# Shift and scale accumulated in the experts' column order, and the gate row broadcast placed later

**Trace summary.** How to read it: one execution, slowest core, us unless ns; L and a number is a source line. 1 busy time by engine, 2 the same in 40 slices (tenths; PEclk the granted TensorE clock), 3 DMA queues, 4 the chain that set the end, 5 groups by cost and what they waited for, 6 DMA issues and landing times.

```text
span 1856.5 us, 26120 instructions
## 1 busy us (share of the span) xinstructions
PE 1763.9 (95%) x10306; PEld 1016.1 (55%) x10306; DVE 899.4 (48%) x1087; ACT 393.7 (21%) x477; POOL 0.9 (0%) x5
## 2 busy tenths in 40 slices
PE   1979999999999999999999999999999999999996
PEld 1868747786777677687444444444444443434342
DVE  5876766866757644457432333333233332323334
ACT  3010014432322333334211101111011111101011
POOL 0000000000000000000000000000000000000000
PEclk8989999989989999999999999999999999999998
DMA  9996597779868945355699999999999999999995
GB/s 374 386 387 257 191 378 291 295 274 351 303 249 317 339 151 212 148 189 237 247 422 422 422 422 422 422 422 422 423 421 422 422 422 422 422 423 421 422 422 237
DMA packets 137004, 641.92 MB, mean 346 GB/s; under 512 B 8578, under 2 KB 8706, under 8 KB 76674
## 3 DMA queue, kind: packets, MB, share of 16 engines
q1 hardware_dynamic: 136256, 637.08, 86.2%
q10 hardware_dynamic: 562, 2.55, 0.4%
q0 software_dynamic: 144, 1.70, 0.2%
HBM read 639.20 MB, written 2.10 MB: 345 GB/s over the span
## 4 chain that ended last, share of the span: by engine, by line
PE 68%; DMA 24%; DVE 6%; ACT 1%; issue 1%; SPq 0%; DVEq 0%; ACTq 0%
DMA ring<-in_exp_w 19%; PE ps L925 16%; PE ps L889 6%; PE ps L658 5%; PE ps L659 5%; PE ps L660 5%; PE ps L628 5%; DVE r_m L1296 4%; PE ps L912 3%; PE ps L867 3%; PE ps L571 3%; PE ps L584 3%; DMA ring<-in_branch_w 2%; DMA ring<-in_ada_w 2%; PE ps L753 2%; PE ps L754 2%
## 5 line engine op out<-in xcount | busy, mean ns | idle before, releaser
L925 PE MATMUL ps<-ring 128*64 128x512 f32 x2048 | 464.8, 596 | 5.8 <-DMA ring<-in_exp_w 5.8
L925 PEld LDWEIGHTS ps<-ring 128*64 128x64 f32 x2048 | 143.1, 137 | 291.7 <-issue 291.7
L1664 DVE TENSOR_TENSOR r_h<-r_h,ps 128x1024 f32<-128x1024 f32 x124 | 145.8, 1218 | 205.8 <-PE ps L912 205.8
L659 PE MATMUL ps<-g_lo,h_hi 128*128 128x512 f32 x512 | 201.7, 394 | 0.0
L1637 DVE TENSOR_TENSOR r_c<-ps,scale 128x512 f32<-128x512 f32 x65 | 44.7, 688 | 292.6 <-PE ps L867 291.7
L1209 ACT ACTIVATE r_m<-ps 128x512 f32<-128x512 f32 x32 | 19.1, 597 | 697.7 <-PE ps L925 697.7
L658 PE MATMUL ps<-mix_hi,h_hi 128*128 128x512 f32 x384 | 157.9, 411 | 0.0
L1095 ACT ACTIVATE mix_hi<-ring 128x1024 fp32r<-128x1024 f32 x96 | 101.7, 1062 | 261.1 <-PE ps L660 261.1
L1403 DVE TENSOR_TENSOR g_lo<-ring,mix_hi 128x1024 fp32r<-128x1024 f32 x96 | 117.5, 1225 | 77.7 <-ACT mix_hi L1095 76.9
L660 PE MATMUL ps<-mix_hi,h_lo 128*128 128x512 f32 x384 | 151.6, 395 | 0.0
L867 PEld LDWEIGHTS ps<-r_c,xparts 128*128 128x128 bf16 x3120 | 108.8, 118 | 50.9 <-issue 49.5
(11 more groups left out here) (267 smaller groups left out, 1745.8 us busy)
## 6 DMA issues: line engine op xcount, KB each, us to landing
ring<-in_exp_w SPq DMA_DIRECT2D x320, 1024.0 KB, 20.2
ring<-in_w_in SPq DMA_DIRECT2D x40, 2048.0 KB, 10.1
r_b<-in_exp_w SPq DMA_DIRECT2D x64, 1024.0 KB, 22.1
ring<-in_ada_w SPq DMA_DIRECT2D x24, 2048.0 KB, 18.7
ring<-in_ada_w SPq DMA_DIRECT2D x48, 1024.0 KB, 5.1
ring<-in_w_o SPq DMA_DIRECT2D x8, 2048.0 KB, 7.7
ring<-in_w_in SPq DMA_DIRECT2D x12, 1024.0 KB, 14.9
ring<-in_branch_w SPq DMA_DIRECT2D x6, 2048.0 KB, 9.7
```

Of the source, the lines that this page charges most:

```text
L659: mm(ps[:, b + t, :], h, lo[:, cols], start=False, stop=False)
L925: last = mm(ps[m * NWIN:(m + 1) * NWIN, 2, :], xe[:, k, :], chunk(2 * c + m)[:, kk * F:(kk + 1) * F], start=(k == 0), stop=(k == KT - 1))
L1664: V.tensor_tensor(x1n, x1n, ps[:, (6, 4)[b]:(6, 4)[b] + 2, :].rearrange("p b n -> p (b n)"), ALU.add).then_inc(added, 1)
```

**Timings so far.**

| | before |
|---|---|
| median of 3 runs | 1859.7 us (1859.21 to 1860.25) |
| the profiled execution's own time | 1858.33 us |
| its span | 1856.5 us |
| granted TensorE clock, mean | 0.981 |
| busy share of TensorE / VectorE / ScalarE | 95% / 48% / 21% |
| chain that ended last | PE 68%, DMA 24%, DVE 6%, ACT 1%, issue 1% |
| gate products (L659), mean of one | 394 ns |
| `ada_one` (L1394) | x45, 105.5 us busy |

**Task.**

```python
mod = c @ ada_w[l] + ada_b[l]                       # (1, 2048) @ (2048, 6*2048)
sh1, sc1, gt1, sh2, sc2, gt2 = jnp.split(mod, 6, axis=-1)
h = modulate(rmsnorm(x, norm1_g[l]), sh1, sc1)
u = h @ w_in[l]
...
merged = (gates[:, :, 0] * y_a + gates[:, :, 1] * y_b
          + gates[:, :, 2] * y_c + gates[:, :, 3] * y_d)
x = x + gt1[:, None, :] * (merged @ w_o[l])
h2 = modulate(rmsnorm(x, norm2_g[l]), sh2, sc2)
x = x + gt2[:, None, :] * hier_moe(h2, ...)         # top 2 of 8 experts in the best of 4 groups
return rmsnorm(x, final_g)
```

**Patch.** Three edits. VectorE reads the tile of `ada_w` for SH2 and SC2 with a step of four columns and writes `acc` contiguously in the order `(j m)`; GT2 stays as it was. TensorE takes contiguous 128-column pieces of `acc`. The four `second_rest` of the second token tile are issued ahead of the GT2 row's broadcast and not behind it.

```diff
-            acc_k = acc.rearrange("p (c q j) -> p c j q", c=4, j=4)
...
                 for k in range(KT):
-                    part = acc[:, k * P:(k + 1) * P] if SH2 + g == GT2 else acc_k[:, k // 4, k % 4, :]
-                    last = mm(ps[:, 6, k:k + 1], part, ones[:, 0:1], start=True, stop=True)
+                    o = k * P if SH2 + g == GT2 else k % 4 * MIX + k // 4 * P
+                    last = mm(ps[:, 6, k:k + 1], acc[:, o:o + P], ones[:, 0:1], start=True, stop=True)
                 last.then_inc(summed, 1)
...
             for b in range(2):
                 pe.wait_ge(lo_ready, b + 1)
                 first_rest(1, 2 + b, 4 + b)
+            for b in range(4):
+                second_rest(1, b, 2 + b)
             pe.wait_ge(diag2_ready, 1)
             pe.wait_ge(lo_ready, 4)
...
             last.then_inc(gt2_row, 1)
-            for b in range(4):
-                second_rest(1, b, 2 + b)
-
...
-                w = slot(ADA)[:, k % 2 * D:(k % 2 + 1) * D]
+                w, total = slot(ADA)[:, k % 2 * D:(k % 2 + 1) * D], acc
+                if SH2 + g != GT2:
+                    w = w.rearrange("p (m j) -> p j m", j=4)
+                    total = acc.rearrange("p (j m) -> p j m", j=4)
                 if k == 0:
-                    ins = V.tensor_scalar(acc, w, ccol[:, k:k + 1], None, ALU.mult)
+                    ins = V.tensor_scalar(total, w, ccol[:, k:k + 1], None, ALU.mult)
                 else:
-                    ins = V.scalar_tensor_tensor(out=acc, in0=w, scalar=ccol[:, k:k + 1], in1=acc, op0=ALU.mult,
+                    ins = V.scalar_tensor_tensor(out=total, in0=w, scalar=ccol[:, k:k + 1], in1=total, op0=ALU.mult,
                                                  op1=ALU.add)
```

**Predicted.** TensorE was taken as the bound where the change acts, VectorE close behind. 1859.7 us less a gain of 12 plus a price of 13 to 25 gives 1861 to 1873, likeliest 1867 us; range 1854 to 1877 us.

**Outcome.** Slower: a run takes 0.84% more time than it did.

| | before | after |
|---|---|---|
| median | 1859.45 us (4 runs) | 1874.93 us (4 runs, 1873.51 to 1875.46) |
| ratio, 95% interval | 1 | 1.0084 [1.0072, 1.0097] |
| span of the profiled execution | 1856.5 us | 1873.3 us |
| granted TensorE clock, mean | 0.981 | 0.976 |

The change makes the kernel 15.5 us slower (0.84%, clear of the noise); about 7 us were forecast (1859.7 to 1867 us). In the spans the two profiles differ by 16.8 us.

What follows compares the result with a forecast made beforehand.

Steps and rivals of the forecast that it cites:

- An accumulation of 3.8 to 4.4 us, read off a stepped reduction: VectorE's accumulation with the 16-byte step: 3.8 to 4.4 us expected in place of 2.345 us, from a stepped reduction's time.
- The first sum 13 to 23 us later: First gate group: 15 slower accumulations and the opening multiplication, less idle time absorbed, start the first sum 13 to 23 us later.
- The opening multiplication: VectorE's multiplication opening the first gate group: claimed to add about 2 us with the stepped read.
- VectorE's idle time: First gate group: 14.5 us idle behind ScalarE and 4 us elsewhere, claimed to absorb about 11 us of the price.
- No clock back at the first sum: At the first sum TensorE, idle ahead of it, was claimed to get no clock back; no size given.
- A gain of 12 us: Two contiguous sums 7.9 us, clock in the second group about 3 us, moved broadcast 1.2 us; together 12 us.
- The 3 us of clock behind the second sum: Second group: products at half the full clock behind the long sum cost about 3 us, counted as gain.
- The moved broadcast: Row's broadcast moved behind the last corrections, where TensorE idles 1.30 us: claimed to gain 1.2 us.
- The second group hides the price, 0 to 2 us: Second gate group: branch products (block 30.2 us, VectorE needs 29.5) hide nearly all the stepped read's price; 0 to 2 us added.
- The forecast price, 13 to 25 us: VectorE's stepped weight reads in both gate groups: claimed to add 13 to 25 us in all.

**Why the prediction named the right main cause and missed the size.**

The kernel became 15.5 us slower (1859.45 to 1874.93 us). The main cause is VectorE's read of the `ada_w` tiles with a step of 16 bytes: one accumulation takes 3.91 us in place of 2.345 us. With the columns laid out beforehand, and all else of the change kept, it takes 2.344 us and the kernel 1854.12 us; the step alone costs 1.17%, 21.8 us, and the rest of the change gains 6.1 us. The forecast was 1867 us: a gain of 12 us and a price of about 19 us. Two steps of it failed, the size of the gain and the claim that the second gate group hides its price.

- *An accumulation of 3.8 to 4.4 us, read off a stepped reduction.* Right, 3.91 us. The prediction's 1.8 and 1.04 ns an element are not what the two rows give by division (1189 / 576 = 2.06 and 759 / 576 = 1.32 ns), but the difference is the same, 0.75 ns. The accumulation pays 0.76 ns an element more ((3908 - 2344) / 2048), though the reduction's step is 256 bytes. An 8-byte step costs nothing (2344 ns). The Trainium skill says on the page "Advanced Engine Details and Errata", section "SBUF Cachelines", that a line has 16 bytes and that at least two accesses must hit one for full speed. By that rule 8 bytes are free and 16 are not; the measurements agree.
- *The first sum 13 to 23 us later.* It came 12.6 us later, just under this range, though the accumulation was inside its own. The opening multiplication cost 0.8 us more (2105 ns against 1281) and not 2, and VectorE's idle time absorbed 11.7 of 24.3 us, near the 11 us estimated. By the prediction's own terms the upper end was 22 us and not 23.
- *No clock back at the first sum.* Right: TensorE idles 6.48 us ahead of it and runs it at 1.2 GHz, so that the contiguous sum takes 6.96 us and not 3.63 us. This half of the sums' gain was counted nevertheless, an inconsistency of the sum.
- *A gain of 12 us.* This term failed. With the step's price taken away it measures 6.1 us (4 to 8 us by the interval). The two sums were taken at 3.63 us each, and took 5.27 and 3.63 us without the step. The 3 us of clock behind the second sum are no sure gain, since the clock can fall behind a short sum as well (without the step products of 0.63 us follow it within a microsecond, and with the step, in the trace of the changed kernel, they do not). The moved broadcast brought nothing: alone it measured 1.0004 [0.9994, 1.0014], and not a gain of 1.2 us.
- *The second group hides the price, 0 to 2 us.* This step failed as well; the group pays 8.0 us. It compared VectorE's work (29.5 us a block) with the block's length (30.2 us), and left out who else waits for the accumulations. The tiles of `ada_w` are loaded as accumulations free their buffers, and the branch weights stand behind these loads in the same DMA queue. Counted from the end of the first sum, the second load of branch weights was issued 81.7 us later with the step and 76.7 us later without. From the end of one sum to the start of the next the group took 130.2 us with the step and 122.2 us with the step taken away (121.0 us before the change). Of these 8.0 us, 3.9 are longer waits for the branch weights (4.14 and 3.52 us against 2.49 and 1.27), 3.1 are the branch products behind the second wait, which ran partly at half the clock (10.20 against 7.13 us), and 1.0 are gate products at half the clock behind the first sum (12 against 7 of them). With the branch weights ahead of the tiles in the queue the group takes 116.9 us with the step and 116.4 us without; that move brings 13.4 us to the kernel with the step (1860.78 us) and 5.8 us to the kernel before (1854.06 us). The difference, 7.6 us, is the part that goes through the queue.

So the ledger is: 12.0 us in the first group (its sum starts at 405.87 us with the step, at 393.87 us without), 1.7 us in that sum, which runs at the lower clock (6.96 and 5.27 us), and 8.0 us in the second group, some 7 of it through the DMA queue; together 21.7 us, beside the 21.8 us of the comparison; less 6.1 us. That the two agree to a tenth is chance: the ratios leave about 3 us either way, and a group with unchanged instructions differed by 1.6 us between two traces.

The forecast price, 13 to 25 us, held the 21.8 us, but partly by luck: the first group cost less than forecast and the second four times its upper bound. What put the time near the top of the range was above all the gain taken at twice its size.

The hidden step could be seen in the trace of the kernel before, whose chain that ended last already runs from an accumulation through the queue to the branch products:

```profile
473.75 2.27 DVE r_m L1394
...
476.41 9.80 DMA ring<-in_branch_w
```

**What to carry to other kernels.**

Before a stepped read is moved from one engine to another, price it on the engine that gets it, by the step in bytes; here a step of two fp32 columns was free for VectorE and nearly so for TensorE (3.90 against 3.63 us a sum), and a step of four was not. An operation with slack of its own may still hold back a transfer: look in the issuing queue at what stands behind the loads that wait for it. And do not book a clock that falls behind a sum of small products as won when the sum is made shorter.

**What the runs showed of the hardware.**

- VectorE, fp32 in SBUF, 128x2048: a multiply-add with one operand read with a step of 16 bytes takes 3908 ns; contiguous or with 8 bytes 2344 ns. A multiplication by a scalar takes 2078 to 2105 ns at 16 bytes; at 8 bytes it takes 1280 to 1284 ns, as fast as contiguous (1280 to 1281 ns).

```profile
L1395 DVE TENSOR_SCALAR r_m<-ring,col x3: 1280/1283/1284, 298.5 to 530.4; 128x2048 f32<-128x2048 f32 x3
```

This is the row of the kernel with a step of two (min, median and max of three operations, one of which is contiguous).

- TensorE's loads of 128x128 fp32 weights: the 32 loads of a sum take 7.4 us with a step of 16 bytes at the full clock at their start, 3.90 us with 8 bytes and 3.63 us contiguous, these two at a granted clock of 1.00. At half the clock the contiguous ones take 6.96 us.
- Behind the sum of SC2 of 3.63 us the granted clock stayed at 1.00 in the kernel after (543 to 560 us), and behind the same sum, with the step taken away or with the branch weights first, products of 0.63 us, half the full clock, follow. With the same TensorE instructions the drop came or stayed away, so its price in one trace is not surely the change's.
